# Turning 128x128 blocks of probabilities as two products in 64-column tiles instead of one transpose

### Which function is being tuned?

```python
def gqa_attend(q, k, v, dist, valid, table, sink=None):
    logits = jnp.einsum('nqgrd,nlgd->ngrql', q, k).astype(jnp.float32) * ATTN_SCALE + t5_bias(table, dist)
    p = masked_softmax(logits, valid, sink)
    return jnp.einsum('ngrql,nlgd->nqgrd', p.astype(v.dtype), v)

def b_finish(x, o_cmp, o_sel, o_win, z, gl, gate, w_out):
    ...
    mix = jnp.sum(jax.nn.sigmoid(gl)[..., None] * ob * jax.nn.silu(z), axis=2)
    return x + gate * (mix.reshape(n, t, HD) @ w_out)
```

### Which lines change?

In both pair loops a full turn (128 keys) is written as two products. Each has 64 columns of the probabilities as its stationary operand and the 128x128 identity as its moving one, and writes 64 partitions of the same 128 columns of PSUM. The turns with 64 rows of output (compressed branch) stay transposes.

```diff
@@ -1367,7 +1367,12 @@
                                 else:
                                     kb, s = item
                                     n, src = P, PB[:, un["slot"] + s, un["at"] + kb * P:un["at"] + (kb + 1) * P]
-                                last = pe.transpose(PS[0:n, bank, i * P:(i + 1) * P], src, ident)
+                                if n == P:
+                                    for half in range(2):
+                                        rows = slice(half * HDIM, (half + 1) * HDIM)
+                                        last = pe.matmul(PS[rows, bank, i * P:(i + 1) * P], src[:, rows], ident, start=True, stop=True)
+                                else:
+                                    last = pe.transpose(PS[0:n, bank, i * P:(i + 1) * P], src, ident)
                         last.then_inc(sem(ph + "_tr"), 1)
```

### What does the profiler show before the change?

How to read it: one execution, slowest core, us unless ns; L and a number is a source line. 1 busy time by engine, 2 the same in 40 slices (tenths; PEclk the granted TensorE clock), 3 DMA queues, 4 the chain that set the end, 5 groups by cost and what they waited for, 6 DMA issues and landing times.

```text
span 1635.5 us, 31919 instructions
## 1 busy us (share of the span) xinstructions
PE 1549.8 (95%) x11930; PEld 1422.5 (87%) x11930; DVE 920.7 (56%) x2453; ACT 615.5 (38%) x1358; POOL 485.2 (30%) x294
## 2 busy tenths in 40 slices
PE   4999999997899999899999999999999999997997
PEld 2789899996799998799999989999999999986897
DVE  5635545545636344555755556555565565668455
ACT  4433334433116163224444344343443434444113
POOL 2221322224801533291121212212122121168570
PEclk8999999999899999899999999999999999999999
DMA  9333333333413164201120411201010010143832
GB/s 343 111 118 110 110 110 110 110 110 145 183 44 95 47 201 135 60 27 37 30 60 16 94 31 36 79 23 43 24 43 26 24 43 24 30 116 90 278 114 104
DMA packets 82738, 144.64 MB, mean 88 GB/s; under 512 B 19186, under 2 KB 54290, under 8 KB 82290
## 3 DMA queue, kind: packets, MB, share of 16 engines
q1 hardware_dynamic: 69354, 128.11, 23.9%
q10 hardware_dynamic: 10288, 8.46, 1.6%
q0 software_dynamic: 2944, 6.04, 1.3%
HBM read 128.44 MB, written 19.35 MB: 90 GB/s over the span
## 4 chain that ended last, share of the span: by engine, by line
PE 86%; DVE 4%; ACT 3%; issue 2%; DMA 2%; SPq 2%; ACTq 1%; POOL 0%; DVEq 0%
PE PS L1084 16%; PE PS L1086 16%; PE PS L1085 15%; PE PS L1370 10%; PE PS L1383 10%; PE PS L1350 5%; PE PS L1351 5%; PE PS L1515 2%; PE PS L1360 2%; DMA WR<-sw_v 1%; PE PS L1312 1%; PE PS L1379 1%; PE PS L1332 1%; ACT PT L1754 1%; SPq L642 1%
## 5 line engine op out<-in xcount | busy, mean ns | idle before, releaser
L1084 PE MATMUL PS<-HT_r,WR_r 128*128 128x344 f32 x1296 | 431.6, 333 | 2.3 <-POOL WR_r L710 1.8
L1086 PE MATMUL PS<-HT_r,WR_r 128*128 128x344 f32 x1296 | 417.1, 322 | 0.0
L1085 PE MATMUL PS<-XT_r,WR_r 128*128 128x344 f32 x1296 | 416.8, 322 | 0.0
L708 POOL TENSOR_TENSOR WR_r<-WR,ONE 128x1024 fp32r<-128x1024 f32 x58 | 114.2, 1970 | 943.3 <-DMA WR<-w_b 595.9
L1746 ACT ACTIVATE PB<-PB,NM 128x257 f32<-128x257 f32 (+9 forms) x384 | 249.2, 651 | 144.6 <-DVE NM L2162 144.4
L1084 PEld LDWEIGHTS PS<-HT_r,WR_r 128*128 128x128 f32 x1296 | 247.0, 191 | 4.6 <-issue 3.7
L1085 PEld LDWEIGHTS PS<-XT_r,WR_r 128*128 128x128 f32 x1296 | 246.9, 191 | 0.0
L1086 PEld LDWEIGHTS PS<-HT_r,WR_r 128*128 128x128 f32 x1296 | 246.4, 190 | 0.0
L2175 DVE COPY PT<-PS 128x256 f32<-128x256 f32 (+2 forms) x192 | 121.5, 633 | 203.4 <-PE PS L1370 203.4
L1370 PE MATMUL PS<-CST,PB 128*128 128x128 f32 (+1 forms) x1360 | 210.7, 280 | 5.3 <-ACT PT L1754 3.0
L1754 ACT ACTIVATE PT<-PS 128x512 f32<-128x512 f32 (+2 forms) x192 | 104.2, 543 | 289.7 <-PE PS L1370 289.7
(11 more groups left out here) (332 smaller groups left out, 2448.7 us busy)
## 6 DMA issues: line engine op xcount, KB each, us to landing
WR<-w_ada SPq DMA_DIRECT2D x64, 512.0 KB, 5.5
WR<-w_b SPq DMA_DIRECT2D x32, 512.0 KB, 3.3
WR<-w_a SPq DMA_DIRECT2D x16, 512.0 KB, 4.4
STR<-scratch SPq DMA_DIRECT2D x128, 48.0 KB, 1.9
XT<-x SPq DMA_DIRECT2D x8, 516.0 KB, 6.6
HT<-x SPq DMA_DIRECT2D x8, 516.0 KB, 7.2
HT<-x_mid SPq DMA_DIRECT2D x8, 516.0 KB, 5.4
STR<-scratch SPq DMA_DIRECT2D x128, 32.0 KB, 1.9
```

The costliest lines, as they stand in the source:

```text
L1084: pe.matmul(out, hw[:, k, :], high, start=(k == 0), stop=False)
L1085: pe.matmul(out, hw[:, k, :], low, start=False, stop=False)
L1086: return pe.matmul(out, lw[:, k, :], high, start=False, stop=(k == NC - 1))
```

### What were the times without the change?

| what | value |
|---|---|
| median of 3 runs | 1636.43 us (1631.26 to 1637.99) |
| profiled execution, own time | 1637.44 us |
| its span in the profile | 1635.5 us |
| mean granted TensorE clock | 0.975 of full speed |
| TensorE matmul busy | 1549.8 us (95%) |
| TensorE weight load busy | 1422.5 us (87%) |
| VectorE busy | 920.7 us (56%) |
| ScalarE busy | 615.5 us (38%) |
| GpSimd busy | 485.2 us (30%) |

### What did the forecast say?

The prediction took TensorE to set the end, with matmuls busy for 95% of the span. It summed 1636 + 137 (turns) + 35 (entering and leaving the 64 column form) - 10 (filled waits) = 1798 us, between 1765 and 1835.

### Faster or slower?

Change in run time: +10.3%.

The kernel with the change takes 1802.54 us (median of 4 runs, 1798.87 to 1804.94) against 1633.85 us before (4 runs): ratio 1.1027, 95% interval 1.1003 to 1.1051. That is 168.7 us more, 130 ns for each of the 1,296 full turns.

What follows compares the result with a forecast made beforehand.

Steps and rivals of the forecast that it cites:

- 137 us: At the 1,296 full turns: four matmuls of 54 ns instead of one of 110 ns, 106 ns more each, 137 us in all.
- The step of 54 ns: Matmul price for the halves of a turn, read from 20 value matmuls taking 1.31 us; a turn becomes 216 ns.
- strongest way to the other side: Each half a single matmul, tiles overlapping: 108 ns a turn against 110, about 1634 us; chance of within 0.5%: 0.04.
- the cost of entering and leaving the 64 column form: At each of 352 groups of turns, 0.05 to 0.15 us: 18 to 53 us, taken as 35 us in the sum.
- 63 ns a value matmul: Value products: 10% of the span over 2,592 matmuls gives 63 ns, not 54; a reason for the entering and leaving cost.
- The 10 us hidden under other waits: Longer turns may fill some ten microseconds of waits elsewhere, taken off the sum as 10 us.

### Why was the prediction right, and where it was loose?

The prediction was 1798 us, between 1765 and 1835, and slower; the kernel took 1802.54 us against 1633.85.

**The main cause: a float32 product takes TensorE twice as long as a transpose of the same block.** The prediction read this from counts. The value products and the full turns are 1,296 each in the plan, but the trace of before had 2,592 matmuls for the first and 1,296 for the second, so a product is two matmuls and a transpose is one. With each turn written as one full-width float32 product, without column tiles, the kernel took 1775.13 us against 1636.25: 138.9 us, 107 ns a turn. Of the 166.3 us that the change costs against the same runs of before, this is 84%. The prediction had 137 us for it. With each transpose issued twice instead, which also makes two matmuls a turn, the kernel took 1766.37 us, so the number of matmuls alone is 130.1 us of the 138.9. The Trainium skill ("FP8 and Floating Point Precision", TensorE Precision Notes) says that true float32 is made in four passes through the array. The traces show two matmuls a product, each stepping at about 110 ns for 128 moving columns; no run here shows a pass. The Trainium skill's page "TensorEngine Tiling (Array Packing)", under Restrictions, says that column tiling shuts out the transpose mode for float32. No run here shows this, and a turn written as two half-width transposes was not run.

**The step of 54 ns, from the value products, was right.** It priced a half at 54 ns a matmul, read from the value products of the same form. In the trace after, 12 value matmuls step by (0.88 - 0.28) / 11 = 55 ns and 16 of the halves by (1.04 - 0.27) / 15 = 51 ns, and with each pair of halves issued twice the kernel took 2062.77 us, 201 ns more for four more matmuls a turn. The prediction's strongest way to the other side, halves of one matmul each, overlapping, at 108 ns a turn, fell with its first half: there are four matmuls a turn (5,184 in all). Its second half is true. With both halves of a turn put into the same column tile (the upper 64 rows of each block are then left out) the kernel took 2067.38 us, 204 ns a turn more, and the matmuls stepped by 109 ns instead of 51. Two tiles do work at once; that only brings two half-width products back to the cost of one full-width product.

**The step that was loose: the cost of entering and leaving the 64 column form.** The prediction put 0.05 to 0.15 us on each of 352 groups, 35 us in all, as if every group paid. Its two reasons were weak. It saw that the first weight product behind value products takes 0.42 us instead of 0.32; but behind transposes, which have the full width, it takes 0.40 us. And its 63 ns a value matmul came from a share rounded to 10% of the span, which can be 60 to 66. The net sum is near: the halves cost 1802.54 - 1775.13 = 27.4 us more than full-width products. But it is not paid by every group. With halves only in the 152 groups directly behind value products, which have the 64 column form already, and full-width products in the other 200, the kernel took 1767.71 us. So at the 152 groups the halves save 1775.13 - 1767.71 = 7.4 us, and in the 200 they cost 1802.54 - 1767.71 = 34.8 us, 0.17 us a group. The traces, added up stretch by stretch, say the same: 8.0 us saved behind value products, 35.8 us lost in the 140 other stretches. In the timeline 2 turns between two full-width operations stretch from 0.51 us as full-width products to 0.84 us as halves, 0.33 us for one change there and one back. A group pays less on average because many groups stand directly behind another group or ahead of value products. Behind value products 4 turns take 1.72 us as full-width products and 1.68 as halves, measured from the first value matmul; and where products with 32 stationary columns follow, 1.90 and 1.68 us, since the halves then save a change. So what is paid is the change between widths, 0.17 to 0.22 us each by these numbers, and not the group. "TensorEngine Tiling (Array Packing)" of the Trainium skill, Key Properties, says that a change of the tiling mode, not of the tile alone, drains TensorE. The traces agree on where time is lost: at the border between widths, and not between alternating tiles, which step by 51 ns.

**The 10 us hidden under other waits** measured about that: TensorE's idle time fell from 85.7 to 76.3 us. The mean granted clock adds little: at 0.975 before and 0.979 after, the time lost to the lower clock is, by an estimate from these numbers, 41 and 38 us. With each transpose of the kernel before issued twice, the cost was 100 ns a turn where the timeline steps by 110, so there too about 10 us were absorbed.

**The sum.** 137 + 35 - 10 = 162 us were forecast. The runs have 138.9 us for the float32 product and 27.4 us net for the tiles, with what hides already taken off in both: 166.3 us. The forecast was 4.5 us low. Its parts are less exact than that: 137 us was meant before anything was hidden, and the runs with everything doubled show that some of it was; and the 35 us were spread over all groups where 200 lose 34.8 us and 152 gain 7.4. The mechanism was right, but that the total came within 4.5 us is in part luck.

### What carries over to other kernels?

Before writing a transpose as a product, count the matmuls in the trace against the products in the source: here a float32 product had two and a transpose one, and two column tiles of 64 did not bring the time back. Price a new form from the same form elsewhere in the same trace, as start to start steps and not as durations, and put the cost of a change of form only where the number of stationary columns changes. Where products must have 64 columns, let neighbours alternate between the two column tiles, and put them beside others of that form.

### What did the runs show of the hardware?

- Two column tiles of 64 work at once, but they depend on the order of issue. With all lower halves ahead of all upper halves in each group, the kernel took 1908.11 us, 105.6 more than alternating, where full serialization cost 264.8. A group of 8 matmuls (4 in one tile, then 4 in the other) took 0.66 us, as alternating; a group of 16 (8, then 8) took 1.53 us against 1.04 alternating and 1.91 in one tile. In all 171 groups of 16 the first matmul of the second tile started 6 ns after the fifth of the first tile, when three of the first were still to come; in the 38 groups of 8 it started 6 to 14 ns after the first, again with three to come. That it passes at most three waiting matmuls is a reading of these two lengths; no run with another order tested it.
- A matmul with 64 stationary columns, when its neighbours lie in the same column tile, takes as long as one with 128: a step of 109 ns, against about 110.
- A change of the number of stationary columns cost 0.17 to 0.22 us: 0.33 us for two changes (0.51 to 0.84 us for 2 turns), 0.22 us less where one change is saved (1.90 to 1.68 us), nothing clear where none is added.
- The mean granted clock hardly moved with the turns: in the profiled executions it was 0.975 with one transpose a turn, 0.979 with the halves and 0.987 with eight matmuls a turn. It was somewhat higher with more work on TensorE, and so explains none of the loss.
